# Modulation blocks moved into the gate tiles of a convolution layer, gate evictions re-placed, and the projection one tile ahead

### What is the reference?

```python
# end of the first block
gate = jax.nn.sigmoid(rms_norm(h, ple_norm_w[l]) @ w_ple_gate[l] + b_ple_gate[l])
h = h + gate * (p[l] @ w_ple_proj[l])
return rms_norm(h, final_norm_w)

# a layer of the second block (here a convolution layer, i = 0 and 3)
shift, scale, gate = modulation(c, mod_w[i], mod_b[i])       # silu(c) @ mod_w[i] + mod_b[i], in thirds
h = modulate(rmsnorm(x, norm_g[i]), shift[:, None], scale[:, None])
x = x + gate[:, None] * conv_branch(h, *conv_p)              # the context (256 more columns) likewise in layer 0

def conv_branch(h, w_in, dw, db, ln_g, ln_b, w_out):
    a, b, gate = jnp.split(h @ w_in, 3, axis=-1)
    y = a * jax.nn.sigmoid(b)
    y = depthwise_conv(y, dw, db)                            # 31 taps
    y = jax.nn.silu(layernorm(y, ln_g, ln_b))
    return (y * jax.nn.silu(gate)) @ w_out
```

### What does the change do?

- The eight mod blocks that stood behind the second weight block of convout0 stand in the plan behind each of the eight gate blocks of conv0. TensorE multiplies one of them in each gate tile of conv0, after the seventh input tile (k = 6), instead of five ahead of convout0's first tile and three within it.
- They need the PSUM bank that a third gate buffer used. Gate tiles 0 to 6 now alternate between two buffers instead of three, in both convolution layers.
- ScalarE evicts gate tile 5 and rounds a weight block behind the first Silu instead of the second, and gate tile 6 (with the rounding of convout's first block) behind the fifth instead of the eighth.
- In conv1 the sum for the layer norm's variance follows the whole of gate tile 5 instead of its fourth input tile; in conv0 it stays.
- In gate1 the projection for tile m + 1 is done behind gate tile m, the square of tile m - 1 ahead of the sigmoid of tile m, and VectorE's weighted sums of tile m - 1 ahead of its wait for tile m.

```diff
@@ -105,7 +105,7 @@
 
 IN_ORDER = [base + m for base in (0, 12, 8, 16, 4, 20) for m in range(4)]
 MODS = {"out1": {1: 4, 3: 2, 5: 2}, "gate1": {3: 2, 5: 2, 6: 2, 7: 2},
-        "conv0": {1: 8}, "convout0": {1: 8, 3: 2, 4: 2, 5: 2, 6: 2},
+        "conv0": {1: 8, **{m: 1 for m in range(16, 24)}}, "convout0": {3: 2, 4: 2, 5: 2, 6: 2},
         "rkvg": {1: 8, 11: 2, 13: 2, 15: 2, 16: 2}, "rwkvout": {1: 2, 2: 2, 3: 2, 5: 2},
         "attn_qk": {1: 8, 11: 2, 13: 2, 15: 2, 17: 2}, "attnout": {1: 4, 6: 2, 10: 2}, "conv1": {1: 8}}
 
@@ -1115,23 +1115,29 @@
 
             @block.tensor
             def _(pe):
-                for m in range(DT):
-                    if m >= 2:
-                        pe.wait_ge(g_read, m - 1)
-                    tile_product(pe, PS[:, (m % 2) * 512:(m % 2) * 512 + 512], TX,
-                                 fresh=(split_low, base_low, 1) if m == 0 else None, mods=(2, (), 5 * 512) if m == 0 else (0, (), 0))
+                def projected(m):
                     if m == 0:
                         pe.wait_ge(loads, 48)
                         pe.wait_ge(direct_done, 3)
-                    if m == 1:
-                        pe.wait_ge(sq_used, base_csq + DT - 1)
-                        mm(RSTD[:, TX:TT], C("ones"), cacc).then_inc(sq_used, 1)
                     if m >= 2:
                         pe.wait_ge(p_added, m - 1)
                     for k in range(2):
                         last = mm(PS[:, 1024 + (m % 2) * 512:1536 + (m % 2) * 512],
                                   WP[:, m // 4, (2 * (m % 4) + k) * P:(2 * (m % 4) + k + 1) * P], PE_[:, k, :], k == 0, k == 1)
                     last.then_inc(p_done, 1)
+
+                for m in range(DT):
+                    if m >= 2:
+                        pe.wait_ge(g_read, m - 1)
+                    tile_product(pe, PS[:, (m % 2) * 512:(m % 2) * 512 + 512], TX,
+                                 fresh=(split_low, base_low, 1) if m == 0 else None, mods=(2, (), 5 * 512) if m == 0 else (0, (), 0))
+                    if m == 1:
+                        pe.wait_ge(sq_used, base_csq + DT - 1)
+                        mm(RSTD[:, TX:TT], C("ones"), cacc).then_inc(sq_used, 1)
+                    if m < 2:
+                        projected(m)
+                    if 1 <= m < DT - 1:
+                        projected(m + 1)
                     if m in (2, 3, 4):
                         mod_blocks(pe, 2, 5 * 512)
                     if m == 6:
@@ -1161,10 +1167,10 @@
                     if m == 5:
                         mod_copy(a, 1, 5 * 512, MOD_ROWS)
                     round_block(a, PSTART["gate1"] + min(m + 3, DT))
+                    if m >= 1:
+                        S.square(a, m - 1)
                     a.wait_ge(blocks_done, PSTART["gate1"] + m + 1)
                     act(GT[:, m, :], PS[:, (m % 2) * 512:(m % 2) * 512 + 512], ACT.Sigmoid, bias=V("b_ple_gate", m)).then_inc(g_read, 1)
-                    if m >= 1:
-                        S.square(a, m - 1)
                 a.preload_act_table_set(LN_EXP)
                 S.square(a, DT - 1)
                 round_block(a, PSTART["gate1"] + DT + 2)
@@ -1203,14 +1209,14 @@
                         v.wait_ge(sq_used, base_csq + m - 1)
                     vtt(cacc, cacc, csq[:, m % 2, :], ALU.add).then_inc(sq_used, 1)
                 for m in range(DT):
+                    if m >= 1:
+                        v.wait_ge(sq_ready, S.base + m)
+                        weighted(m - 1)
                     v.wait_ge(g_read, m + 1)
                     v.wait_ge(p_done, m + 1)
                     vtt(GT[:, m, :], PS[:, 1024 + (m % 2) * 512:1536 + (m % 2) * 512], GT[:, m, :]).then_inc(p_added, 1)
                     v.wait_ge(p_added, m + 1)
                     vtt(X[:, m, 0:TX], X[:, m, 0:TX], GT[:, m, :], ALU.add).then_inc(x_final, 1)
-                    if m >= 1:
-                        v.wait_ge(sq_ready, S.base + m)
-                        weighted(m - 1)
                 mod_add(v, 1, 5 * 512)
                 v.wait_ge(sq_ready, S.base + DT)
                 weighted(DT - 1)
@@ -1325,7 +1331,7 @@
                      lambda m: Z[:, m, :])
 
             def gate_area(m):
-                return PS[:, (2, 0, 1)[m % 3] * 1024:(2, 0, 1)[m % 3] * 1024 + width] if m < DT - 1 else TAPS_PS
+                return PS[:, m % 2 * 1024:m % 2 * 1024 + width] if m < DT - 1 else TAPS_PS
 
             def gate(v, k):
                 v.wait_ge(silued, past + k + 1)
@@ -1376,15 +1382,14 @@
                         else:
                             tensor_taps(pe, m - 1)
                     for m in range(DT):
-                        if m == 1:
-                            pe.wait_ge(a_read, past + DT)
-                        if m == 2:
-                            pe.wait_ge(b_read, past + DT)
-                        if 3 <= m < DT - 1:
-                            pe.wait_ge(g_read, past + m - 2)
+                        if m < 2:
+                            pe.wait_ge((a_read, b_read)[m], past + DT)
+                        elif m < DT - 1:
+                            pe.wait_ge(g_read, past + m - 1)
                         if m == DT - 1:
                             pe.wait_ge(stats_made, 2 * j_ + 2)
-                        tile_product(pe, gate_area(m), width, behind=(3, S.total) if m == 5 else None)
+                        tile_product(pe, gate_area(m), width, behind=(3 if j_ == 0 else DT - 1, S.total) if m == 5 else None,
+                                     mods=(0, (6,) if j_ == 0 else (), 4 * 512))
                         if m == 0:
                             tensor_taps(pe, DT - 1)
                         if m == 2:
@@ -1425,9 +1430,8 @@
                         a.wait_ge(z_scaled, past + k + 1)
                         act(Z[:, k, 0:width], Z[:, k, 0:width], ACT.Silu, scale=V("conv_ln_g_2", past + k),
                             bias=V("conv_ln_b_2", past + k)).then_inc(silued, 1)
-                        if k == 1:
-                            gate_and_round(5)
-                    gate_and_round(6)
+                        if k in (0, 4):
+                            gate_and_round(5 + k // 4)
 
                 @block.gpsimd
                 def _(g):
@@ -1499,7 +1503,7 @@
             done["part"] = first + 3 * DT + 1
 
             add_products(f"convout{j_}", width, lambda m, c: MODL[:, layer, 16 + m, c:c + 1],
-                         2 if j_ == 0 else 0, split=(last_gate_and_high, last_gate_and_low), splits_first=True, mods=[(3, 4 * 512, MOD_ROWS, (5, (2, 4, 6)), (), 0, 1), (4, 5 * 512, MOD_ROWS, (0, ()), (2, 3, 4, 5), 6, 6)] if j_ == 0 else (),
+                         2 if j_ == 0 else 0, split=(last_gate_and_high, last_gate_and_low), splits_first=True, mods=[(3, 4 * 512, MOD_ROWS, (0, ()), (), 0, 1), (4, 5 * 512, MOD_ROWS, (0, ()), (2, 3, 4, 5), 6, 6)] if j_ == 0 else (),
                          sums=([sa[:, n, 0:width] for n in range(2)], sb_[:, 0, 0:width]))
 
         memory("conv0", True, ROOM - TX)
```

### What does the profiler show before the change?

One profiled execution on the slowest core, in us unless ns is written; L12 is line 12 of the kernel. 1 busy time (PEld: TensorE's weight loads), 2 busy tenths in 40 slices (PEclk: granted clock), 3 DMA queues, 4 the chain that ended last, 5 costly groups with the idle time before them and its releaser, 6 DMA issues. The chain is left out here.

```text
span 2878.8 us, 66284 instructions
## 1 busy us (share of the span) xinstructions
PE 2567.0 (89%) x28752; PEld 1967.1 (68%) x28752; DVE 1498.0 (52%) x2443; ACT 1102.2 (38%) x1769; POOL 851.5 (30%) x470
## 2 busy tenths in 40 slices
PE   7998899989899996888888886989999999898987
PEld 5776577667678685767777775857788655475665
DVE  4734589752641313566666663434540266524975
ACT  4633321152453432545545443234422344332233
POOL 2413201512212124555545540212323200032132
PEclk9999899989879897999999999989999999998998
DMA  4224444323444442111111000542312200044431
GB/s 156 81 70 136 140 123 128 92 97 114 162 153 154 154 145 74 42 42 52 39 53 53 31 15 31 205 154 66 112 60 79 65 1 1 9 175 134 137 102 66
DMA packets 83662, 266.40 MB, mean 93 GB/s; under 512 B 11824, under 2 KB 12848, under 8 KB 82992
## 3 DMA queue, kind: packets, MB, share of 16 engines
q1 hardware_dynamic: 74160, 237.00, 25.9%
q10 hardware_dynamic: 9216, 25.17, 2.2%
HBM read 203.08 MB, written 36.70 MB: 83 GB/s over the span
## 5 line engine op out<-in xcount | busy, mean ns | idle before, releaser
L375 PE MATMUL ps<-h_parts_conv,w_parts_one 128*128 128x512 f32 x3168 | 583.1, 345 | 12.1 <-DVE h_parts_conv L361 11.2
L375 PEld LDWEIGHTS ps<-h_parts_conv,w_parts_one 128*128 128x128 f32 x3168 | 497.8, 192 | 100.4 <-issue 13.2
L375 PE MATMUL ps<-scratch_scan 64*64 64x64 f32 (+1 forms) x16704 | 382.8, 234 | 97.0 <-issue 57.1
L375 PEld LDWEIGHTS ps<-scratch_scan 64*64 64x64 f32 x16704 | 344.3, 136 | 141.4 <-issue 106.9
L443 POOL TENSOR_TENSOR w_parts_rwkv_out<-ring,w_parts_rwkv_out 128x1024 fp32r<-128x1024 f32 x79 | 189.4, 2399 | 720.1 <-ACT w_parts_rwkv_out L372 720.1
L443 POOL TENSOR_TENSOR w_parts_one<-ring,w_parts_one 128x1024 fp32r<-128x1024 f32 x83 | 208.2, 2510 | 610.3 <-ACT w_parts_one L372 610.2
L372 ACT ACTIVATE scratch_scan<-ps 128x384 f32<-128x384 f32 x560 | 238.8, 495 | 330.1 <-PE ps L375 182.6
L375 PE MATMUL ps<-h_parts_attn,w_parts_rwkv_out 128*128 128x512 f32 (+1 forms) x1536 | 329.2, 373 | 0.0
L375 PEld LDWEIGHTS ps<-h_parts_attn,w_parts_rwkv_out 128*128 128x128 f32 x1536 | 264.2, 189 | 58.4 <-issue 9.4
L372 ACT ACTIVATE scratch_conv<-ps 128x768 f32<-128x768 f32 (+2 forms) x90 | 65.0, 722 | 498.3 <-PE ps L375 498.3
L369 DVE SCALAR_TENSOR_TENSOR scratch_conv<-scratch_conv,vec 128x512 f32<-128x512 f32 (+1 forms) x408 | 252.7, 692 | 0.2
(11 more groups left out here) (221 smaller groups left out, 3344.2 us busy)
## 6 DMA issues: line engine op xcount, KB each, us to landing
ring<-in_weights SPq DMA_DIRECT2D x311, 512.0 KB, 3.7
rwkv_spill<-scratch_conv ACTq DMA_DIRECT2D x64, 384.0 KB, 2.3
stream<-rwkv_spill SPq DMA_DIRECT2D x64, 384.0 KB, 3.6
scratch_conv<-scratch_conv SPq DMA_DIRECT2D x128, 103.1 KB, 2.2
scratch_conv<-scratch_conv SPq DMA_DIRECT2D x128, 67.4 KB, 2.0
x_spill<-stream SPq DMA_DIRECT2D x2, 3072.0 KB, 11.7
y_spill<-scratch_scan SPq DMA_DIRECT2D x8, 384.0 KB, 2.7
scratch_rwkv_out<-y_spill SPq DMA_DIRECT2D x8, 384.0 KB, 6.5
```

Of the source, the lines that this page charges most:

```text
L375: return nc.tensor.matmul(o, l, r, start=start, stop=stop)
```

### How long did it take before?

| | |
|---|---|
| time, median of 3 | 2874.22 us (2872.94 to 2877.18) |
| profiled execution, its own time | 2880.59 us |
| its span | 2878.8 us |
| TensorE matmul busy | 2567.0 us (89%) |
| VectorE / ScalarE / GpSimd busy | 1498.0 (52%) / 1102.2 (38%) / 851.5 us (30%) |
| granted TensorE clock, mean | 0.949 |

### Faster or slower?

New time over old: 0.9933, so faster.

| | before | after |
|---|---|---|
| time, median | 2876.32 us (2872.94 to 2877.43, 5 runs) | 2860.82 us (2855.05 to 2862.41, 5 runs) |
| ratio after / before, 95% interval | | 0.9933 (0.992 to 0.9947) |
| profiled execution, own time / span | 2880.59 / 2878.8 us | 2856.01 / 2854.2 us |
| granted clock, mean | 0.949 | 0.953 |

What follows compares the result with a forecast made beforehand. TensorE was taken to wait for the ring at the seam from conv0 to convout0, held up by mod blocks. Terms 14.2 + 1 - 4.2 + 1 - 0.5 = 11.5 us gave 2862.7 us, range 2856 to 2869.

Steps and rivals of the forecast that it cites:

- The mechanism: Between conv0 and convout0, the mod blocks, not the split, hold up the product for 18.7 us while TensorE waits for the ring.
- the sum, 11.5 us: Whole kernel: seam 14.2, first tile 1, gate tiles -4.2, gate1 1 and conv1 -0.5 give a gain of 11.5 us.
- The seam: Between conv0's last gate tile and convout0's first tile: falls from 18.7 to 4.5 us, a gain of 14.2.
- The first tile: convout0's first tile: three mod blocks leave it, 1.9 us, counted as 1 because it runs close behind the splits.
- The gate tiles: conv0: eight added mod blocks cost 4.5 to 5.1 us, counted as 4.2 since one falls into a wait for stacked taps.
- the strongest way to be slower: conv0: the ring starves each gate tile by 2.5 us, 20 us in all, about 2883 us; chance of slower 0.03.
- gate1: End of gate1: weighted sums of tile 6 leave the 6.47 us tail, the last tile ends a projection later; gain 1 us.
- conv1: conv1: variance sum later, eviction before the last weight block earlier; the 2.24 us wait may grow by 0.5 us.

### Why was the prediction right, and which terms were off?

The forecast was 2862.7 us; the kernel takes 2860.82. The mechanism was the one named, and the sum, 11.5 us, was short by 4 against the medians and by 5 against the stretches of the traces. That the time came nearer than the gain, to 1.9 us, is luck: the forecast starts from 2874.22 us, the median of three runs, and the median of five is 2876.32.

**Main cause.** The kernel is faster because the mod blocks left the seam, which shrank by 16.4 us, from 18.73 to 2.29; what they cost in the gate tiles is 5.7 us. Before, TensorE stood for most of 18.7 us between the last gate tile of conv0 and the first of convout0, because five mod blocks were to be multiplied there and the fourth could not be loaded: its ring slot belonged to convout0's second weight block. The DMA queue's own waits of the kernel before, between 585 and 640 us (total, times, longest), and the chain on GpSimd and TensorE:

```profile
SPq L206 <- POOL w_parts_one L443: 10.1, 1, 10.1
```

```profile
615.44 2.34 POOL L1439 TENSOR_TENSOR w_parts_one<-ring,w_parts_one 128x1024 fp32r<-128x1024 f32 x1 [9.69 <-ACT w_parts_one L372]
625.81 2.70 POOL L443 TENSOR_TENSOR w_parts_one<-ring,w_parts_one 128x1024 fp32r<-128x1024 f32 x1 [8.04 <-ACT w_parts_one L372]
```

```profile
618.28 1.93 PE L375 MATMUL ps<-ring,sc 128*32 128x256 f32 x16 [2.64 <-PEq L1353]
```

The second part ends at 625.81 + 2.70 = 628.51, the queue has stood 10.1 us for it, the load lands 3.6 us later, and TensorE goes on at 632.11. Changing the order of the loads alone took 8.2 us off the seam, with the mod blocks still there; moving the mod blocks alone, with the old evictions, took 16.4 off it and left the kernel at 0.995 of its time; the changed kernel with the mod blocks put back at the seam waits 9.91 us for the same load, and its seam is 16.90 us. The old seam adds up as 2.64 us of waiting for the program block to begin, 5.17 us of mod blocks (1.93 and three of 1.08) and 9.24 + 1.58 + 0.17 us of waits for loads, 18.8 in all.

**The seam: step mis-sized.** I took 4.5 us for what would be left, from 3.8 us in layer 3 and its fewer columns, as if all of that were splitting. Most of it was a wait: in layer 3 GpSimd's last part ended at 2818.12, 1.98 us after TensorE's last gate tile, and ScalarE's first split began at 2818.45:

```profile
2815.77 2.35 POOL L1439 TENSOR_TENSOR w_parts_rwkv_out<-ring,w_parts_rwkv_out 128x1024 fp32r<-128x1024 f32 x1 [7.12 <-ACT w_parts_rwkv_out L372]
2818.45 1.67 ACT L372 ACTIVATE h_parts_conv<-scratch_conv 128x512 fp32r<-128x512 f32 x3 [2.75 <-PEq L1353]
```

So it was in conv0: GpSimd's part for convout0's first block ended at 617.78, 2.14 us after the last gate tile, the first split began at 618.11 and TensorE's first mod block at 618.28. With the mod blocks moved and nothing else changed, GpSimd's part begins as long after the variance sum as before (22.4 us), but TensorE ends 24.80 us after it instead of 22.66, so both end together (620.32 and 620.31). What is left in the changed kernel is 2.29 us: the first split on ScalarE starts 0.31 us after TensorE ends, and the first tile's split (rounding on ScalarE, remainder on VectorE) takes 1.98 us. This mis-sized term is 2.2 us of the shortfall.

**The first tile.** Three mod blocks leave it (1.9 us), and I counted 1 for fear of the splits. The first two tiles got 2.1 us shorter: the wait for splits came, 1.35 us, but the clock, which the sum left out, did not fall and made up for it. TensorE idles 2.29 us, and the granted clock of the stretch stays at 1.00; before, it was 0.50 between 618 and 634 us and the first tile began slow, 5.19 us for 18 of the 48 listed products of a tile, which takes 8.65 us in the middle of convout0 (18/48 of it are 3.2). With seams of 10.53 us (only the order of the loads changed) and 16.90 us (mod blocks put back) the same 18 took 4.35 and 4.66 us. The Trainium skill, page TensorE: Matmul & The Clock Gate, section "What's actually happening", has the throttled state as the default, released by activity; the half clock (0.50) in the 16 us of which TensorE was busy for 4.73 agrees with it.

**The gate tiles.** I counted 4.2 us for eight mod blocks at 0.56 to 0.64 us, one of them hidden by the wait for stacked taps; the pair of traces shows 4.4 (80.70 to 85.10 us), but the last taps ran 1.3 us faster in the second, at a granted clock of 1.00 instead of 0.78; two executions of the changed kernel show them at 5.37 and 7.06 us, so this is scatter and not the change. Against the kernel with the mod blocks put back, where these taps took the same 5.37 us, it is 5.7 (79.44 to 85.10), 0.71 us a block, 1.5 us more than I counted. Nothing was hidden: with the mod block in the first gate tile the stacked taps came 12.50 us after that tile's start instead of 11.88. TensorE waited for no load and no gate buffer in any gate tile: the strongest way to be slower, a ring that starves each tile by 2.5 us, did not happen.

**gate1.** I said 1 us; it was 2.1 of 78.4. The last gate tile did end a projection later, as I said, 63.81 us after the stage's first tile began instead of 61.77. But the sums behind it could start 1.8 us sooner, at 68.14 us instead of 69.95: the tail behind the last tile shrank by more than I allowed.

**conv1.** I said the wait for its last weight block may grow by 0.5 us: it grew from 2.24 to 2.75. But the seam behind it fell by 0.37 and the wait for the variance sum, 0.66 us, is gone; together 0.3 us gained instead of 0.5 lost. GpSimd's last part no longer holds up this seam either (2791.52, before TensorE's end at 2791.87); now ScalarE's last Silu does, which ends at 2793.52.

**Evictions placed anew.** Not in my sum, and in the full change they carry nothing that shows: with the mod blocks moved the seam is 2.32 us with the old evictions and 2.29 with the new. With the mod blocks back at the seam they are worth 1.8 us.

**The sum once more.** Against the forecast the terms were off by +2.2 us (seam), +1.1 (first tile), -1.5 (gate tiles, at one clock), +1.1 (gate1) and +0.8 (conv1), together 3.7: 15.2 us, against 15.5 between the medians. The gate tiles' error offsets part of the others, so the sum is closer than its terms.

**What is open.** Some 7 us of the 24.6 between the two profiled spans lie behind convout0 outside the changed lines. The stretch from there to layer 2 took 1159.4 to 1161.5 us in three executions with the mod blocks moved and 1165.3 to 1171.7 in three without; no run shows whether that is the change or scatter. The medians, 15.5 us apart, don't need them, and the interval of the ratio, 15 to 23 us, does not decide it.

### What carries over to other kernels?

Where loads go out strictly in order through a small ring, look at which earlier block frees the slot of the block that is waited for, and when that block is done with: the order in the plan can cost more than the work itself, and one number of the plan showed it here (8.2 us, where the five mod blocks' own work was 5.2). Filler work of a bound engine belongs where its data has a full tile's time to land, not at a seam where the other engines hold the slots. A wait at the start of a program block is no fixed price: check which engine ended last ahead of it before carrying it to another seam. Before two traces are compared stretch by stretch, look at the granted clock of instructions that no one changed: the taps here differed by 1.3 us between the two kernels and by 1.7 us between two executions of the same one.

### What did the runs show of the hardware?

TensorE's granted clock did not drop in a stretch with idle times of 2.29 and 1.35 us (1.00 between 617 and 638 us), while it was 0.50 in the 16 us of the old seam, with 4.73 us busy, and 0.82 in the 12 us behind it. The shorter seam gave back the slow start of the next tile as well.

At eight seams (convout0 in six traces, convout1 before and after) the first work of the new program block began 0.29 to 0.33 us after the last instruction of the old one had ended, whichever engine that was on: GpSimd at four of them, TensorE at two, ScalarE at two. In the kernel before it was GpSimd, 2.14 us behind TensorE.

The same 64 tap matmuls took 5.37 us at a granted clock of 1.00 and 7.06 us at 0.76 in two executions of the changed kernel. From convout0 to layer 2, where the code is the same, the kernel before took 1165.9 us and the one with only the order of the loads changed 1171.7; the scan in there, where TensorE alternates with VectorE and ScalarE, took 657.8 and 665.0. Whether that is scatter or follows from the loads is not shown.
